# A decoder layer on one core: samples' keys turned earlier, output units in another order, TensorE's head loop written out

## The diff under test

In each head TensorE turns the samples' keys behind the sixth value tile, and ScalarE makes the scaled keys behind the seventh. VectorE then takes the keys' low part before the values', and the copies by DMA follow in that order. TensorE no longer waits for the last value tile ahead of the first stage, but in the first chunk's second stage. The output units begin with three tiles of each third. TensorE's program is written out for all four heads; the other engines keep their loops.

```diff
-            sq = Squares(OUT_ORDER)
+            HEAD_OUT = [(m, n) for n in range(3) for m in range(3)] + [(m, n) for m in range(3, KT) for n in range(3)]
+            sq = Squares(HEAD_OUT)
...
-                        for part, dst, order in ((v_part, v3, (0, 1, 0)), (k_part, k3, (0, 0, 1))):
-                            sp.wait_ge(*K["part_lo"](h * 2 + (1 if part is v_part else 2)))
+                        for part, dst, order in ((k_part, k3, (0, 0, 1)), (v_part, v3, (0, 1, 0))):
+                            sp.wait_ge(*K["part_lo"](h * 2 + (1 if part is k_part else 2)))
...
-                        act.wait_ge(*K["kT"](h * NJ + 1))
-                        act.wait_ge(*K["staged"](h + 1))
-                        act.activation(k_part[:, 0, :], ps[0:64, 4, 0:DH], ACT.Copy, scale=tk[0:64, 8, 1:2])
-                        act.activation(kws[:, :], ps[0:64, 4, 0:DH], ACT.Copy, scale=tk[0:64, 8, 1:2]).then_inc(K["kw_done"].sem, 1)
+                            if t == 6:
+                                act.wait_ge(*K["kT"](h * NJ + 1))
+                                act.wait_ge(*K["staged"](h + 1))
+                                act.activation(k_part[:, 0, :], ps[0:64, 4, 0:DH], ACT.Copy, scale=tk[0:64, 8, 1:2])
+                                act.activation(kws[:, :], ps[0:64, 4, 0:DH], ACT.Copy, scale=tk[0:64, 8, 1:2]).then_inc(K["kw_done"].sem, 1)
...
+                        dve.wait_ge(*K["kw_done"](h * NJ + 1))
+                        dve.tensor_tensor(k_part[:, 1, :], kws[:, :], k_part[:, 0, :].bitcast(F32), ALU.subtract
+                                          ).then_inc(K["part_lo"].sem, 1)
                         dve.wait_ge(*K["vm_kept"](h * NTT + NTT))
                         dve.tensor_tensor(v_part[:, 1, :], vx[0:64, 8, 0:DH], v_part[:, 0, :].bitcast(F32), ALU.subtract
-                                          ).then_inc(K["part_lo"].sem, 1)
-                        dve.wait_ge(*K["kw_done"](h * NJ + 1))
-                        dve.tensor_tensor(k_part[:, 1, :], kws[:, :], k_part[:, 0, :].bitcast(F32), ALU.subtract
                                           ).then_inc(K["part_lo"].sem, 1)
...
                         if p:
                             pe.wait_ge(*K["b5_read"](h * NJ + p))
+                        else:
+                            pe.wait_ge(*K["vm_kept"](h * NTT + NTT))
...
-                        pe.wait_ge(*K["qk_ready"](h * 4 + 4))
-                        pe.sem_inc(K["passed"].sem, 1)
-                        for i in range(2):
-                            ins = pe.transpose(ps[0:64, 4, 128 * i:128 * i + 128], kk[:, i, SEQ:T], ident[:, :])
-                        ins.then_inc(K["kT"].sem, 1)
-                        pe.wait_ge(*K["vm_kept"](h * NTT + NTT))
+                            if t == 5:
+                                pe.wait_ge(*K["qk_ready"](h * 4 + 4))
+                                pe.sem_inc(K["passed"].sem, 1)
+                                for i in range(2):
+                                    ins = pe.transpose(ps[0:64, 4, 128 * i:128 * i + 128], kk[:, i, SEQ:T], ident[:, :])
+                                ins.then_inc(K["kT"].sem, 1)
...
-                        for u, (m, n) in enumerate(OUT_ORDER):
+                        for u, (m, n) in enumerate(HEAD_OUT):
                             t0, w = UNITS[n]
                             if u < 3:
                                 pe.wait_ge(*K["step_act"](h * 24 + 21 + u + 1))
+                            elif u == 3:
+                                pe.wait_ge(*K["h_kept"](h * NJ + NJ))
                             elif u >= 6:
                                 pe.wait_ge(*x_added(h * 24 + (u - 5)))
...
-                    with pe.Fori(0, H - 1) as h:
-                        body(h, False)
-                    body(H - 1, True)
+                    for h in range(H):
+                        body(h, h == H - 1)
```

## The program it belongs to

```python
def token_mixer(h, ...):
    z = h @ w_in
    ...
    qk, new_buf = causal_conv(z[..., s0:s0 + 2 * MLSTM_W], conv_buf, conv_w, conv_b)
    qk = jax.nn.silu(qk)
    ...
    q = heads(qk[..., :MLSTM_W])
    k = heads(qk[..., MLSTM_W:]) * (DH ** -0.5)
    ht, C, n, m = mlstm_chunked(q, k, heads(vm), ...)   # chunks of 128 prompt tokens; 8 tokens per sample
    ...
    y_b = jax.nn.sigmoid(o) * hn.reshape(B, T, MLSTM_W)
    mix = jax.nn.sigmoid(g_a) * y_a + jax.nn.sigmoid(g_b) * y_b
    return mix @ w_out, new_buf, C, n, m, v

# in mlstm_chunked, per chunk
    kw = kb * jnp.swapaxes(jnp.exp(g - m_new[..., None]), 1, 2)[..., None]
    C_new = a_prev[..., None, None] * C + jnp.einsum('bshd,bshe->bhde', kw, vb)
    n_new = a_prev[..., None] * n + jnp.sum(kw, axis=1)
```

## The kernel as it stood

| | before |
|---|---|
| median of three runs | 2879.93 us (2878.13 to 2885.66) |
| profiled execution | 2888.01 us, span 2886.2 us |
| granted TensorE clock, mean | 0.985 |
| TensorE matmuls busy | 2803.4 us, 97% |
| VectorE busy | 1424.4 us, 49% |
| ScalarE busy | 844.4 us, 29% |
| GpSimd busy | 109.9 us, 4% |

### One profiled run, no edit

The page is one execution under the profiler, slowest core; times in us unless marked ns, Lnnn a source line. Parts: engine busy times, 40 slices in busy tenths (PEclk is TensorE's granted clock), DMA queues, the critical chain, the costliest instruction groups (busy, mean ns, idle before and its releaser), DMA issues. The chain is left out here.

```text
span 2886.2 us, 44186 instructions
## 1 busy us (share of the span) xinstructions
PE 2803.4 (97%) x17385; PEld 2717.1 (94%) x17385; DVE 1424.4 (49%) x3004; ACT 844.4 (29%) x1370; POOL 109.9 (4%) x176
## 2 busy tenths in 40 slices
PE   7899999999999898999999999999899999999998
PEld 5899999999999798999999999999899999999998
DVE  5644555555444736346446435634764444444445
ACT  4422222222212522342343244244521111111113
POOL 0000000000002100000000000000300000000002
PEclk9999999999999899999999999999999999999999
DMA  7232232322210205122121222212111111111111
GB/s 239 88 103 73 87 102 87 102 87 87 73 44 16 60 16 151 43 71 82 50 66 56 68 64 69 75 51 66 52 44 44 44 44 44 44 44 44 44 44 63
DMA packets 171140, 196.84 MB, mean 68 GB/s; under 512 B 9197, under 2 KB 160009, under 8 KB 170966
## 3 DMA queue, kind: packets, MB, share of 16 engines
q1 hardware_dynamic: 170578, 194.98, 21.2%
q10 hardware_dynamic: 342, 0.15, 0.0%
q0 software_dynamic: 96, 0.00, 0.0%
HBM read 174.65 MB, written 18.89 MB: 67 GB/s over the span
## 5 line engine op out<-in xcount | busy, mean ns | idle before, releaser
L680 DVE SCALAR_TENSOR_TENSOR xT<-ps,gate_p,xT 128x384 f32<-128x384 f32 (+1 forms) x624 | 347.0, 570 | 112.7 <-PE ps L1089 99.9
L1240 PE MATMUL ps<-hhi,mw_hi 128*128 128x384 f32 (+1 forms) x1152 | 384.0, 333 | 9.3 <-DVE mw_lo L2051 7.6
L974 DVE TENSOR_TENSOR hf<-st,ps 128x384 f32<-128x384 f32 x132 | 70.2, 532 | 644.9 <-PE ps L1110 644.0
L1241 PE MATMUL ps<-hlo,mw_hi 128*128 128x384 f32 (+1 forms) x1152 | 379.2, 329 | 0.0
L1242 PE MATMUL ps<-hhi,mw_lo 128*128 128x384 f32 (+1 forms) x1152 | 379.0, 329 | 0.0
L1108 PE MATMUL ps<-hhi,wa_hi 128*128 128x384 f32 (+1 forms) x1040 | 344.9, 332 | 6.7 <-DVE wa_lo L964 5.2
L1087 PE MATMUL ps<-g_hi,wo_hi 128*128 128x384 f32 (+1 forms) x1056 | 347.0, 329 | 0.0
L1089 PE MATMUL ps<-g_hi,wo_lo 128*128 128x384 f32 (+1 forms) x1056 | 346.3, 328 | 0.0
L1088 PE MATMUL ps<-g_lo,wo_hi 128*128 128x384 f32 (+1 forms) x1056 | 345.6, 327 | 0.0
L1109 PE MATMUL ps<-hlo,wa_hi 128*128 128x384 f32 (+1 forms) x1040 | 342.9, 330 | 0.0
L1110 PE MATMUL ps<-hhi,wa_lo 128*128 128x384 f32 (+1 forms) x1040 | 342.6, 329 | 0.0
(11 more groups left out here) (344 smaller groups left out, 5051.6 us busy)
## 6 DMA issues: line engine op xcount, KB each, us to landing
mw_raw<-in_w_in SPq DMA_DIRECT2D x32, 1024.0 KB, 6.0
ada_raw<-in_w_ada SPq DMA_DIRECT2D x28, 1024.0 KB, 5.1
wa_raw<-in_w_ffn_in SPq DMA_DIRECT2D x22, 1024.0 KB, 5.1
wb_raw<-in_w_ffn_in SPq DMA_DIRECT2D x22, 1024.0 KB, 5.2
wo_raw<-in_w_ffn_out SPq DMA_DIRECT2D x22, 1024.0 KB, 5.0
ada_first<-in_w_ada SPq DMA_DIRECT2D x8, 1024.0 KB, 12.7
ada_raw<-in_w_ada_final SPq DMA_DIRECT2D x8, 1024.0 KB, 5.3
cs<-in_state_mlstm_C SPq DMA_DIRECT2D x32, 256.0 KB, 2.8
```

The costliest lines, as they stand in the source:

```text
L680: ins = dve.scalar_tensor_tensor(out=xT[:, m, t0:t0 + wp], in0=ps[:, bank, 0:wp], scalar=gate_p[:, m:m + 1], in1=xT[:, m, t0:t0 + wp], op0 ...
L974: dve.tensor_tensor(M["hf"][:, t0:t0 + w], M["st"][:, t0:t0 + w], ps[:, up_bank("b", b, i, n), 0:w], ALU.mult).then_inc(C["hidden"].sem, 1)
L1240: pe.matmul(out, wh, xh, start=(j == 0), stop=False)
L1241: pe.matmul(out, wh, xl, start=False, stop=False)
```

## Measured

Run time stayed within half a per cent, down by 0.46%.

The changed kernel takes 2870.82 us (median of six runs, 2867.34 to 2875.41) against 2882.62 us before (six runs, 2878.13 to 2885.66). By these medians it is 11.8 us, or 0.41%, faster. The ratio of the two kernels' times is estimated at 0.9954, with a 95% interval of 0.9940 to 0.9967, which is about 9.5 to 17 us less. Forecast were 2867.3 us and 12.6 us less than before.

A forecast was written before the change was run, and what follows sets the result against it. TensorE, busy for 97% of the span, bounds the kernel, so its waits were summed: 5.9 keys + 2 clock + 3 output units + 1.7 loop = 12.6 us. 2879.9 - 12.6 gives 2867.3 us; range 2861 to 2875.

The forecast's parts named there:

- The gain from the samples' keys: Between value tiles and units: turning behind the sixth value tile removes TensorE's wait for scaled keys entirely, 5.9 us.
- The clock: Behind the keys' gap: half-clock stretches cost about 1.7 us in two of four heads; up to 3.4 us back, 2 counted.
- The output units: Output units: three units of the first third cover 4.3 us of waits; 0.4 us per head remain; about 3 saved.
- The loop: TensorE's loop over the heads: two turns cost 1.7 us of issue, which go when the program is written out.
- The way to the slower side: Longer straight program stalls on fetching code: thirty stalls at 0.85 us cost 25 us, about 2893 us; chance of slower 0.03.

## Review

### Why the prediction came near, and the step that failed

Forecast were 12.6 us less; the medians of six runs each gave 11.8 us. The main cause is that TensorE, which is busy for 97% of the span, idles less in the heads. By the list of waits, those that the change touched fell from 13.0 us (5.9 in a gap of 1.5 us a head ahead of the samples' scaled keys, 5.4 ahead of the output units, 1.7 at the loop's turns) to 5.6 us (4.9 at a new wait ahead of the first sample's state product, 0.7 ahead of the output units). The stretches at a granted clock of 0.50 (half-clock stretches) behind the gap for the keys went with it, which is worth some 3.4 us. That makes 10.8 us.

The list counts a wait from the end of the product before, though the products overlap: 384-column products of 0.34 us start 0.17 us apart. Counted from start to start, less that usual distance, the same waits fell from about 15.2 to 6.4 us; with the clock's 3.4 us that is 12.2 us. The heads became about 12.5 us shorter in the traces: 9.6 us between the first chunk's product of queries and keys and the last chunk's, 1.6 us for the first head's gap and 1.3 us for the fourth head's output units.

The mechanism of the largest term was wrong, and the sum came out near by luck: one step that was too high was met by two that were too low.

- **The gain from the samples' keys failed.** The prediction said that with the keys turned behind the sixth value tile TensorE's wait for the scaled keys "should go entirely: 5.9 us". The transposes did move at no cost that shows, and the old wait did go. But TensorE then came earlier to the first sample's state product and waited there 4.9 us in four heads. With the turn moved alone, 4.3 us of this wait came, so it is mainly the turn's. The prediction took the wait's price as the gain and did not follow the copies behind it: SyncE issues them, and in the first head SyncE stood at its wait for the ninth value tile until 1190.26 us, while the keys' parts were ready at 1185.85. So all twelve copies still went out behind the last value tile, 7.6 us of issue, and VectorE, TensorE's next supplier, waited for their landing. With the six copies of the keys issued ahead of that wait, the wait at the state product was gone, and the stretch from the first to the last chunk fell from 810.4 to 805.3 us. Of the waits, then, the turn saved about 1 us, not 5.9. The Trainium skill says in "DMA: Bandwidth & Descriptors", section "Anatomy of one DMA — SWDGE (gpsimd) path", that DMA engines do not wait on semaphores: the wait happens on the issuing sequencer, before dispatch. The trace agrees: SyncE's queue stood for 25.4 us at one wait for TensorE there, and none of the copies behind it left sooner.
- **The clock was counted too low.** The prediction counted 2 us of up to 3.4 for half-clock stretches behind the gap for the keys. In three traces with that gap (before, the output units' order alone, the loop written out alone), the granted clock fell to 0.50, half of full speed, behind it in 6 of 12 heads, for 3.4 us each time. In three traces without it (the whole change, the turn alone, the keys copied first), it fell in none of 12. A 384-column matmul took 0.52 instead of 0.34 us there, and a stretch of 3.4 us lost about 1.7. Two of four heads make 3.4 us. That the gap starts the stretches rests on these counts; why it did so in half of the heads stays open.
- **The output units brought more than forecast.** The prediction gave 3 us to an order in which three units of the first third cover TensorE's waits for the other thirds' low parts. In the new order alone these waits fell from 5.4 to 0.7 us. The mechanism was right; the fourth head's wait of 1.1 us, put down to another engine, had not been counted, and 0.2 us remain in each of three heads instead of the 0.4 us in four that were forecast.
- **The loop was right in kind and nearly in size.** Forecast were 1.7 us for the two turns. With TensorE's program written out alone, 2.0 us went from the heads, which is what the turns took beyond the usual distance between two products, 1.0 us each. The time of that kernel, 0.9994 of before (0.9983 to 1.0006), cannot show it. The Trainium skill, "Runtime: NRT & Kernel Launch", "Instruction fetch mechanics", says that a taken branch to a page of code not at hand stalls until it is fetched; a turn's 0.85 us of issue would fit that, though no run here separates fetching from the rest of a turn.
- **The way to the slower side did not come.** The prediction feared some thirty stalls of the longer straight program on fetching its code, a number with no row behind it. The trace of the changed kernel shows no issue wait ahead of the projections' matmuls.

In sum, by the list of waits and against the forecast of 12.6 us: waits of the turn 4.9 us less, clock 1.4 and output units 1.7 more, loop the same. That makes 10.8 us; the waits' share that the list leaves out brings it to about 12 us.

### What to carry to other kernels

When work is moved earlier to close a gap, follow its result to its last reader, queue by queue: an engine that issues its transfers in order may stand at an older wait, and then the result is ready early and leaves no sooner. Ask what the bottleneck meets next once it comes early, and price that wait ahead of counting the old one as gained. Where runs differ by as much as the change brings, measure between two fixed points of the stage that was changed.

### What the runs showed of the hardware that was not expected

The gap of 1.5 us ahead of the samples' scaled keys was followed by a stretch at a granted clock of 0.50 in 6 of 12 heads. The new wait at the state product, 0.7 to 1.8 us long with the whole change or with the turn alone, was followed by one in none of 8. Ahead of the old gap TensorE had 256-column products and two transposes, behind it transposes and products of 128 and 8 columns. Ahead of the new wait it had 384-column products, two transposes and four products of 128 columns, behind it products of 257 columns. What of this decides was not tried.

Each small copy costs SyncE's queue about 0.6 us of issue (3.89 us for six of the keys, 3.68 us for six of the values), so twelve in a row are a chain of 7.6 us before the last one has even left.
